# A shift folded into bias columns, and the last two norms dealt out between blocks of products, in a decoder layer on eight cores

**Profiler page.** The page is one execution under the profiler, slowest core; times in us unless marked ns, Lnnn a source line. Parts: engine busy times, 40 slices in busy tenths (PEclk is TensorE's granted clock), DMA queues, the critical chain, the costliest instruction groups (busy, mean ns, idle before and its releaser), DMA issues.

```text
span 976.7 us, 12706 instructions; the slowest of 8 cores (973.0 to 976.7 us)
## 1 busy us (share of the span) xinstructions
PE 867.4 (89%) x4366; PEld 388.3 (40%) x4366; DVE 349.7 (36%) x549; ACT 517.0 (53%) x779; POOL 86.0 (9%) x107
## 2 busy tenths in 40 slices
PE   2486777987999899999898999999999999999995
PEld 1233323432444344443333444444444444444442
DVE  0452648425731641225652222111222221111456
ACT  2155464676778778886667333444333334445542
POOL 5000101211111110123000000000000000000000
PEclk9998879997999999999999999999999999999998
DMA  8993514342100034206809004040042200000224
GB/s 182 167 174 104 141 22 80 84 87 44 33 1 1 1 68 106 87 1 199 146 2 167 4 1 73 14 87 1 1 87 35 53 1 0 1 1 1 88 86 173
DMA packets 13167, 63.49 MB, mean 65 GB/s; under 512 B 1712, under 2 KB 1968, under 8 KB 9392
## 3 DMA queue, kind: packets, MB, share of 16 engines
q0 software_dynamic: 8352, 36.41, 22.6%
q1 hardware_dynamic: 4752, 26.27, 7.8%
HBM read 90.69 MB, written 8.39 MB: 101 GB/s over the span
## 4 chain that ended last, share of the span: by engine, by line
PE 75%; DVE 8%; ACT 8%; issue 5%; DMA 4%; POOL 0%; DVEq 0%; ACTq 0%; POOLq 0%
PE ps L472 65%; PE ps L882 5%; PE ps L835 5%; DMA arena<-win 4%; ACT arena L866 3%; DVE arena L1156 2%; DVE arena L1113 1%; ACT arena L1116 1%; ACT arena L476 1%; DVE arena L530 1%; DVE arena L918 1%; ACT arena L478 1%; DVE arena L484 1%; DVE arena L916 1%; ACT arena L898 1%
## 5 line engine op out<-in xcount | busy, mean ns | idle before, releaser
L472 PE MATMUL ps<-arena 128*128 128x512 bf16 (+3 forms) x3630 | 775.7, 357 | 90.6 <-DMA arena<-wada 32.5
L472 PEld LDWEIGHTS ps<-arena 128*128 128x128 bf16 (+1 forms) x3630 | 324.6, 99 | 495.2 <-issue 171.0
L1147 DVE SCALAR_TENSOR_TENSOR arena<-ps,arena 128x512 f32<-128x512 f32 x128 | 95.2, 750 | 313.6 <-PE ps L472 313.6
L866 ACT ACTIVATE arena<-ps 128x1024 bf16<-128x1024 f32 x158 | 158.9, 1022 | 85.0 <-PE ps L472 39.3
L1134 ACT ACTIVATE arena<-ps 128x512 f32<-128x512 f32 x128 | 76.3, 596 | 213.4 <-PE ps L472 213.4
L835 PE MATMUL ps<-arena 128*128 128x512 bf16 (+1 forms) x320 | 86.5, 352 | 6.6 <-ACT arena L866 4.8
L882 PE MATMUL ps<-arena 128*128 128x512 bf16 (+1 forms) x320 | 87.8, 358 | 2.1 <-DVE arena L498 2.1
L1135 ACT ACTIVATE arena<-arena 128x512 bf16<-128x512 f32 x128 | 80.7, 631 | 11.8
L1016 ACT ACTIVATE arena<-arena 128x512 bf16<-128x512 f32 x56 | 35.3, 631 | 51.5 <-DVE arena L1147 38.9
L874 POOL TENSOR_TENSOR arena<-arena 128x512 bf16<-128x512 f32 x32 | 41.3, 1292 | 217.7 <-ACT arena L873 142.7
L894 DVE COPY arena<-ps 64x512 f32<-64x512 f32 x32 | 22.0, 688 | 74.9 <-PE ps L882 43.2
(11 more groups left out here) (46 smaller groups left out, 278.1 us busy)
## 6 DMA issues: line engine op xcount, KB each, us to landing
arena<-wada POOLq DMA_DIRECT2D x24, 512.0 KB, 8.2
arena<-xt SPq DMA_DIRECT2D x8, 1024.0 KB, 9.5
arena<-xt SPq DMA_DIRECT2D x4, 2048.0 KB, 10.5
arena<-wup POOLq DMA_DIRECT2D x8, 1024.0 KB, 12.7
arena<-wdn POOLq DMA_DIRECT2D x8, 1024.0 KB, 19.1
out<-arena SPq DMA_DIRECT2D x16, 512.0 KB, 2.6
arena<-win POOLq DMA_DIRECT2D x11, 256.0 KB, 40.9
arena<-wo POOLq DMA_DIRECT2D x1, 2048.0 KB, 21.7
```

The lines of the kernel that those rows point to most:

```text
L472: S.op("pe", lambda h: h.matmul(bk(bank, rows, cols), lhsT=lhsT, rhs=rhs, start=start, stop=stop), r=r, w=[bankb[bank]])
L866: S.op("act", lambda h: h.activation(out=PT[p][:, :, c0:c1], in_=PS[:, b0:b0 + 2, c0:c1], func=AF.Exp, scale=sc), r=[bankb[b0], bankb[b0 + ...
L1147: S.op("dve", lambda h, b=b, fb=fb: h.scalar_tensor_tensor(out=X1T[G][:, fb, :], in0=bk(b), scalar=MODCOL[:, 40 + fb:41 + fb], in1=X1T[G][ ...
```

**Starting point.**

| | before |
|---|---|
| time, median of 3 runs | 977.66 us (977.59 to 978.02) |
| time of the profiled execution | 978.23 us |
| span of its slowest core | 976.7 us |
| PE busy | 867.4 us (89%) |
| ACT, DVE, POOL busy | 517.0, 349.7, 86.0 us |
| DMA of the first 122 us, mean of slices of 24 us | 182, 167, 174, 104, 141 GB/s |
| `win` block, `winr`, `wada` block, as landed | 256, 128, 512 KB |
| clock that TensorE was granted, by slices of 24 us, first eight | 9 9 9 8 8 7 9 9 (tenths) |

**Computes.**

```python
D_MODEL, BATCH, SEQ, D_FF = 1024, 8, 2048, 4096
...
def rmsnorm(x, g):
    xf = x.astype(jnp.float32)
    y = xf * lax.rsqrt(jnp.mean(xf * xf, axis=-1, keepdims=True) + EPS)
    return (y * g.astype(jnp.float32)).astype(x.dtype)
...
    for l in range(DEPTH):                                          # DEPTH is 1
        mod = jnp.einsum('bd,de->be', silu_c, w_ada[l]) + b_ada[l]  # (B, 6D)
        sh1, sc1, g1, sh2, sc2, g2 = jnp.split(mod[:, None, :], N_MOD, axis=-1)
        h = rmsnorm(x, norm_mix_g[l]) * (1.0 + sc1) + sh1
        proj = jnp.einsum('bsd,de->bse', h, w_in[l])                # (B, S, 1440)
        y_mla = mla_group(proj[..., :o1], proj[..., o1:o2], proj[..., o2:o3],
                          g_qa[l], w_qb[l], g_kva[l], w_kvb[l])
        y_swa = swa_group(proj[..., o3:o4], proj[..., o4:o5], proj[..., o5:], sinks[l])
        mix = jnp.concatenate([y_mla, y_swa], axis=-1)
        x = x + g1 * jnp.einsum('bse,ed->bsd', mix, w_o[l])
        h = rmsnorm(x, norm_mlp_g[l]) * (1.0 + sc2) + sh2
        u = jnp.square(jax.nn.relu(jnp.einsum('bsd,df->bsf', h, w_up[l])))
        x = x + g2 * jnp.einsum('bsf,fd->bsd', u, w_down[l])
    return rmsnorm(x, final_g)
```

**Change tried.** The shift of the first norm is no longer added to each element of the activations (`x_shift` is gone, and `x_scale` writes the projections' input `HT` itself). Instead the shift, as a bf16 part and the bf16 rest, is multiplied by each block of `w_in` (`bias_cols`, and `bias_v` for the window values), and the sum is added as a bias where each projection leaves PSUM. In the start the `w_in` blocks 0 to 4 are loaded between the two halves of the first eight blocks of `w_ada`; the projections of group 0 are made before the second half of these, and their evacuations (`held`) come after the bias. The squares of `x` have eight buffers of their own and are dealt out apart from their sum. The evacuation of the window values goes from ACT to DVE. `c_norm` and `final` are cut in five parts (the sum, then two of eight blocks at a time), ahead of blocks 3 to 7 of the next group; there are three temporaries in place of two. In the last pass POOL adds the squares of groups 0 to 2, so that one matmul takes the place of eight; for group 3 POOL makes two of the eight last products, and each block is stored alone. The search for buffer addresses is changed to fit the new buffers.

```diff
...
+        SHC, bSHC = tile1("shc", [128, 8, 2], BF16, PH_ALL)
...
-        TK, bTK = [], []
-        for i in range(2):
-            v, b = tile1(f"TK{i}", [128, 512], F32, "a012x")
-            TK.append(v)
-            bTK.append(b)
+        TK = [LATF[:, i, :] for i in range(2)]
+        bTK = bLF
         KPE, bKPE = tile1("KPE", [128, 512], BF16, "a012x")
+        SQX, bSQX = [], []
+        for i in range(8):
+            v, b = tile1(f"SQX{i}", [128, 512], BF16, "sa01")
+            SQX.append(v)
+            bSQX.append(b)
...
-        def x_stat(bank):
-            items = []
-            for k in range(8):
-                def go(k=k):
-                    s = sq_ctr[0] % NSQ
-                    sq_ctr[0] += 1
-                    S.op("act", lambda h: h.activation(out=SQ[s], in_=XT[:, k, :], func=AF.Square),
-                         r=[bXD[k // 4], bXT[k]], w=[bSQ[s]])
-                    mm(bank, None, None, ONESB, SQ[s], k == 0, k == 7, [bONES, bSQ[s]])
-                    if k == 7:
-                        rstd_rows(bank, RX, bRX, D)
-                items.append(go)
-            return items
+        def x_square(k):
+            S.op("act", lambda h: h.activation(out=SQX[k], in_=XT[:, k, :], func=AF.Square),
+                 r=[bXD[k // 4], bXT[k]], w=[bSQX[k]])
+
+        def x_sum(k, bank):
+            mm(bank, None, None, ONESB, SQX[k], k == 0, k == 7, [bONES, bSQX[k]])
+            if k == 7:
+                rstd_rows(bank, RX, bRX, D)
 
         def x_scale(k):
-            S.op("dve", lambda h: h.scalar_tensor_tensor(out=XT[:, k, :], in0=XT[:, k, :], scalar=GC1[:, k:k + 1],
+            S.op("dve", lambda h: h.scalar_tensor_tensor(out=HT[:, k, :], in0=XT[:, k, :], scalar=GC1[:, k:k + 1],
                                                          in1=RX, op0=ALU.mult, op1=ALU.mult),
-                 r=[bXD[k // 4], bXT[k], bRX, bGC1], w=[bXT[k]])
-
-        def x_shift(k):
-            S.op("dve", lambda h: h.tensor_scalar(out=HT[:, k, :], in0=XT[:, k, :], scalar1=MODCOL[:, k:k + 1],
-                                                  scalar2=None, op0=ALU.add),
-                 r=[bXT[k], bMOD[k // 2]], w=[bHT[k]])
+                 r=[bXD[k // 4], bXT[k], bRX, bGC1], w=[bHT[k]])
...
-                        after(st["b"])
+                        if hold[0] is None:
+                            after(st["b"])
+                        else:
+                            hold[0].append(lambda: after(st["b"]))
...
             def swv_after(t):
                 def f(b):
-                    copy_on("act", swv_tile_out(t), bk(b, None, (0, 128)).rearrange("p (a b) -> p a b", a=2, b=64),
-                            [bankb[b]], [bSWV[t]])
+                    S.op("dve", lambda h: h.tensor_tensor(
+                        out=swv_tile_out(t), in0=bk(b, None, (0, 128)).rearrange("p (a b) -> p a b", a=2, b=64),
+                        in1=BIASV.rearrange("p (a b) -> p a b", a=2, b=64), op=ALU.add), r=[bankb[b], bBIASV], w=[bSWV[t]])
                 return f
 
...
+        def pool_sum(acc, bacc, sqs, bsqs, i, n):
+
+            if i == 0:
+                return
+            first = (sqs[0], [bsqs[0]]) if i == 1 else (acc, [bacc])
+            out = (sqs[1], [bsqs[1]]) if i == n - 1 else (acc, [bacc])
+            S.op("pool", lambda h: h.tensor_tensor(out=out[0], in0=first[0], in1=sqs[1], op=ALU.add),
+                 r=first[1] + [bsqs[1]], w=out[1])
+
+        square_items = [(2.0, lambda k=k: x_square(k), None) for k in range(8)]
...
+                        S.op("act", lambda h: h.activation(out=LATF[:, m, :], in_=bk(b), func=AF.Identity, bias=BCOL[:, m:m + 1]),
...
-                    S.op("act", lambda h: h.activation(out=SQ[s], in_=bk(b), func=AF.Square), r=[bankb[b]], w=[bSQ[s]])
+                        S.op("act", lambda h: h.activation(out=QRAW[:, m - 2, :], in_=bk(b), func=AF.Identity,
+                                                           scale=GQKV[:, m - 2:m - 1], bias=BCOL[:, 10 + m:11 + m]),
+                             r=[bankb[b], bCOLS, bBCOL], w=[bQR[m - 2]])
+                    S.op("act", lambda h: h.activation(out=SQ[s], in_=bk(b), func=AF.Square, bias=BCOL[:, m:m + 1]),
+                         r=[bankb[b], bBCOL], w=[bSQ[s]])
...
         first = [4, 5, 6, 7, 0, 1, 2, 3]
-        for i, n2 in enumerate(first):
-            ada_dma(n2, (i + 2) % 8)
-
         def win_dma(blk):
             S.dma("pool", lambda h: h.dma_start(out=WIN[blk].rearrange("p a b -> p (a b)"),
                                                 in_=win_d[blk * 128:(blk + 1) * 128, :]), bWIN[blk], w=[bWIN[blk]])
 
+        for i in range(4):
+            ada_dma(first[i], (i + 2) % 8)
         for blk in (0, 1, 2, 3, 4):
             win_dma(blk)
         S.dma("pool", lambda h: h.dma_start(out=WINR.rearrange("p a b -> p (a b)"), in_=winr_d), bWINR, w=[bWINR])
-        for blk in (5, 6, 7):
-            win_dma(blk)
+        for i in range(4, 8):
+            ada_dma(first[i], (i + 2) % 8)
+        win_dma(5)
...
-        for blk in (8, 9, 10):
+        for blk in (6, 7, 8, 9, 10):
             win_dma(blk)
...
 
         rot0 = Rot([2, 3, 4, 5, 6, 7])
-        xs = x_stat(2)
-        rot0.i = 1
-        for i, n2 in enumerate(first):
-            for f in ada_items(n2, (i + 2) % 8, i % 2):
+        for k in range(8):
+            x_square(k)
+        for i in range(4):
+            for f in ada_items(first[i], (i + 2) % 8, i % 2):
                 f()
             if i == 1:
-                for f in xs:
-                    f()
-            if i == 3:
...
                 for k in range(8):
-                    x_scale(k)
-            if i >= 4:
-                x_shift(2 * n2)
-                x_shift(2 * n2 + 1)
+                    x_sum(k, 2)
...
+        for k in range(8):
+            x_scale(k)
         x_dma(1, [bWIN[10]])
-        ada_dma(8, 0)
-        ada_dma(9, 1)
-
         lats, kvstat, kr, rope, qstat, kp, vp, qp = a_streams(0, rot0)
+        held = hold[0] = []
+        for part in lats + [kr]:
+            for _, f, _ in part:
+                f()
+        hold[0] = None
+        for i in range(4, 8):
+            for f in ada_items(first[i], (i + 2) % 8, i % 2):
+                f()
+
+        sh = MODCOL[:, 0:8]
+        S.op("dve", lambda h: h.tensor_copy(out=SHC[:, :, 0], in_=sh), r=bMOD[0:4], w=[bSHC])
+        S.op("dve", lambda h: h.tensor_tensor(out=SHL, in0=sh, in1=SHC[:, :, 0], op=ALU.subtract), r=bMOD[0:4] + [bSHC], w=[bSHL])
+        S.op("dve", lambda h: h.tensor_copy(out=SHC[:, :, 1], in_=SHL), r=[bSHL], w=[bSHC])
+
+        def bias_cols(blks, bank):
+            for m in blks:
+                for k in range(8):
+                    if m == 10:
+                        mm(bank, (64, 128), (20, 22), WINR[:, k, :], SHC[:, k, :], k == 0, k == 7, [bWINR, bSHC])
+                    else:
+                        mm(bank, None, (2 * m, 2 * m + 2), WIN[m][:, k, :], SHC[:, k, :], k == 0, k == 7, [bWIN[m], bSHC])
+            m0, n = blks[0], len(blks)
+            p0 = 64 if m0 == 10 else 0
+            S.op("dve", lambda h: h.tensor_copy(out=BTMP[p0:128, m0:m0 + n, :], in_=bk(bank, (p0, 128), (2 * m0, 2 * m0 + 2 * n)).rearrange(
+                "p (a b) -> p a b", a=n, b=2)), r=[bankb[bank]], w=[bBTMP])
+            S.op("dve", lambda h: h.tensor_tensor(out=BCOL[p0:128, m0:m0 + n], in0=BTMP[p0:128, m0:m0 + n, 0],
+                                                  in1=BTMP[p0:128, m0:m0 + n, 1], op=ALU.add), r=[bBTMP], w=[bBCOL])
+
+        bias_cols([0, 1, 2, 3, 4], 0)
+        bias_cols([10], 1)
+        S.op("dve", lambda h: h.tensor_tensor(out=BCOL[:, 12:15], in0=BCOL[:, 2:5], in1=GQKV[:, 0:3], op=ALU.mult),
+             r=[bBCOL, bCOLS], w=[bBCOL])
+        for f in held[:5]:
+            f()
+        run_items(kvstat)
+        held[5]()
+        bias_cols([5], 0)
         swk_, swq_, swv_ = swa_streams(0, rot0)
-        for part in lats + [kvstat, kr, qstat] + rope[:2] + [swk_]:
+        for part in [qstat] + rope[:2] + [swk_]:
             run_items(part)
         for part in kp + vp + rope[2:]:
             run_items(part)
         run_items(qp[0])
         run_items(qp[1])
+        for k in range(8):
+            for i, col in enumerate((MODCOL, SHL)):
+                S.op("dve", lambda h, k=k, i=i, col=col: h.tensor_scalar(
+                    out=SHB[:, i, k, :], in0=ONESB, scalar1=col[:, k:k + 1], scalar2=None, op0=ALU.mult),
+                     r=bMOD[0:4] + [bSHL, bONES], w=[bSHB])
+
+        def bias_v(bank):
+            for k in range(8):
+                for i in range(2):
+                    mm(bank, None, (0, 128), SHB[:, i, k, :], WIN[10][:, k, :], k == 0 and i == 0, k == 7 and i == 1,
+                       [bSHB, bWIN[10]])
+            S.op("dve", lambda h: h.tensor_copy(out=BIASV, in_=bk(bank, None, (0, 128))), r=[bankb[bank]], w=[bBIASV])
+
+        ada_dma(8, 0)
+        ada_dma(9, 1)
...
```

(175 more changed lines are left out.)

38 lines of the change are left out of this document (18 added, 20 removed).

**Estimate beforehand.** PE, busy 89% of the span, was taken as the bound, with time moving where it waits or its clock is down. Terms: 5.5 - 6 - 2.5 - 8 - 8 = -19, about 959 us, range 946 to 970.

**Outcome.** New time over old: 0.9889, so faster.

The kernel after took 967.43 us (median of 4 runs, 966.25 to 968.15), beside 977.84 us for the kernel before on the same chip. The ratio is 0.9889, with a 95% interval of 0.9877 to 0.9901, so the change is worth 10.4 us. The profiled execution took 968.15 us, with a span of 966.5 us on its slowest core, core 7. The spans of the other cores run from 960.3 to 965.4 us.

The account below looks back on a forecast made before the run.

Parts of the forecast that it names:

- The output projection: Output projection: evacuations no longer wait behind lumped norms and the clock no longer falls; 8 of 10 us counted as gain.
- 1.8 us of lower clock: Output projection: 40 matmuls after a wait run at lower clock, 1.8 us lost, twice in the stage.
- The start: Start: added loads and ten held evacuations on ACT bring the latents' last square near 58 us, 5.5 us late.
- the last modulation block: Start: loads put ahead shift its feeding of PE from 39.9 us to near 49 us.
- Attention: Attention stages: 6 us less from the squares of x and 2.5 us less from moving the shift off DVE.
- the squares' waits: Attention stages: PE's 8.5 us of waits for the squares of x shrink, counted as 6 us gained.
- DVE, freed of the 32 additions of the shift: First attention stage: 32 shifts leave DVE, window values come; some 4 us less against 1.5 us, 2.5 us net.
- the bias as 1.5 us of matmuls: Attention stages: bias matmuls cost about 1.5 us, set against some 4 us gained on DVE.
- The last pass: Last pass: waits gone, fewer matmuls and shared last products, together 8 us less.
- matmuls saved by adding squares on POOL: Last pass: 21 matmuls of 0.218 us saved, 4.6 us less.
- 2.8 us of waits: Last pass: PE's waits of 2.8 us go.
- 1 us at the end: Last pass: sharing the last products gives 1 us.

**Why the prediction was right in direction and range, and its gain nearly twice the measured one.**

I had forecast 959 us, 946 to 970, and the kernel took 967.4 us in place of 977.8 us. The main cause of the gain is that DVE no longer holds the evacuations of the output projection behind a second norm whose products wait for ACT. That stretch fell by 8.8 us in the median of the cores (50.9 to 42.2 us), and by 11.5 us on the slowest core when the start of the MLP is counted in. The range held because two terms, the start and the output projection, came out near their size and the other two at about half. With the norm dealt out and two temporaries the whole kernel took 964.5 us; with the norm in one lump and only a third temporary added to the kernel before it took 971.8 us.

**The output projection, forecast 8 us less: right in size, half wrong in its reason.** I said that PE waited 6.6 us for evacuations behind the lumped norms, that 1.8 us of lower clock followed twice, and that dealing out would remove this. All of it went: 7.6 us of idle time (1.1 us of it the wait for the MLP's first relu) and 3.9 us of matmul time on the slowest core. But I gave the third temporary no term at all. It takes the waits for ACT out of the lump, and with the start of the MLP counted in it removed 7.0 us alone, where dealing out removed 9.4 us alone and both 9.8 us. That the sum was not harmed by this is luck: the two remove the same wait. And the two falls of the clock were those of the slowest core: on six of the eight cores it fell once, behind the same three waits. The clock is part of this: in the kernel before, 40 matmuls took 10.49 us after a wait of up to 2.4 us, and with waits of 1.0 us in the same places (the third temporary alone) the granted clock of the stretch was 1.00 on all eight cores. The Trainium skill, in "TensorE: Matmul & The Clock Gate", Part 1, says that the clock of TensorE has just two levels, 1.2 and 2.4 GHz, and falls after idleness; the trace agrees on the two levels: 80 matmuls in 17.44 us are 0.22 us each, and twelve in 5.28 us in the first attention stage of the kernel after, at a granted clock of 0.50, are 0.44 us each.

**The start, forecast 5.5 us more: right.** I reasoned that the `win` blocks put ahead of the last four modulation blocks delay the shift, and that ten held evacuations then stand in a row on ACT. On the slowest core the latents' last square came at 56.8 us, where it came at 52.8 us before, and the first attention unit started 4.5 us later (6.4 us in the median of the cores). I had the last modulation block near 49 us: it fed PE at 46.55 us on the slowest core, and at 45.4 to 50.6 us on the eight, median 47.8 us. On every one of them the first attention unit came 23.3 us after it, so the arrival of that block sets the start. Projections that are made early gain nothing while their evacuations must wait for the bias.

**Attention, forecast 8.5 us less, measured 3.9 us less: the step that failed.** I counted 6 us for the squares' waits and 2.5 us for DVE, freed of the 32 additions of the shift. The waits for the squares did fall, from 8.5 to 0.8 us on the slowest core. But DVE was hardly freed: in the attention stages it was busy 171.7 us in place of 173.5 us. The 24 shifts that left had taken 15.3 us, but the scales, which now write bf16, took 22.0 us in place of 19.4 us, the evacuations of the window values came from ACT with 4.7 us, and there are sixteen operations of 128 by 128 that spread the shift over rows, for the bias of the window values. These I passed over. They took 5.66 us, and they stand ahead of the evacuations of the third and fourth query head, so PE waited 7.6 us. With these sixteen operations moved a few entries later the kernel took 961.4 us, 5.6 us less than the kernel after by the ratios, and attention took 382.4 us: 9 us less than before, close in size to what I had forecast for the kernel as it was. I had counted the bias as 1.5 us of matmuls, and left its DVE work out.

**The last pass, forecast 8 us less, measured 4.1 us less: mis-sized.** I counted 4.6 us for matmuls saved by adding squares on POOL, 2.8 us of waits and 1 us at the end. From the third load of MLP weights to the end the median of the cores fell from 379.3 to 375.2 us. Only the matmuls came in: in the last 227.2 us of the slowest core, which are 223.1 us after the change, PE was busy 4.5 us less and idle 0.4 us more. The waits of 2.8 us went, but waits of 1.0, 0.8 and 0.7 us came, behind a square, a POOL sum and a root. And the shared products lost 0.7 us: six on DVE took 6.07 us beside two on POOL, where eight alone took 5.39 us. The Trainium skill, in "GPSIMD Engine Reference", Specifications, says that POOL shares its SBUF interfaces with VectorE and contends with DVE instructions that have two SBUF inputs; these products have two, and the trace agrees, with a mean of 1.08 us each beside POOL against 0.75 us alone.

**The metric is the slowest core.** The stages' medians add up to 11.9 us less, and the time fell by 10.4 us. On core 7 the stage of group 1 ran at a clock of 0.89 where core 2 had 0.96, and its 501 matmuls took 85.68 us in place of 80.00 us. Why core 7 alone fell back is open: both cores ran the same program.

**What stays open.** The old shift and order with the new norms took 964.8 us, 2.2 us below the kernel after by the ratios and 0.7 us below by the median span, so as built the bias columns did not pay, and whether they cost anything is not shown; with the sixteen operations later they do pay, by 3.4 us. The dealt norm with two temporaries was as fast as with three, or faster (964.5 against 967.0 us by the ratios, intervals that overlap); whether anything but scatter is in that was not tried. That the sequence of loads in the start is what costs the 6.4 us is read from the traces, and was not run alone. The squares' buffers were not run alone either, so their share of the gain in attention is not known.

**What to carry to other kernels.**

When work is taken off an engine by turning it into a bias, list what prepares the bias, on every engine, and place it: sixteen small operations in front of two evacuations cost 5.6 us more than they did a few entries later. Before a lump of work is dealt out, see what paces it; if it is two engines that alternate over two buffers, a third buffer can remove most of the same wait (here 7.0 of 9.8 us), and the two gains do not add. A job shared between DVE and POOL is priced by how long both take side by side, not by how many each gets.

**What the runs showed of the hardware that was not expected.**

- POOL beside DVE slowed DVE's products of two SBUF inputs from 5.39 us for eight to 6.07 us for six, and POOL's own took 3.44 us for two, where one of its adds of the same size took 1.16 us at the shortest.
- Sixteen DVE operations of 128 by 128, bf16 to bf16, took 5.66 us in a row, 0.35 us from one start to the next, where each was busy for 0.25 us.
- In the output projection of the kernel before, PE waited three times, 6.6 us in all, on each of the eight cores. On six cores the clock fell after one of the three, on two cores (the slowest is one) after two, and not always after the same: 40 matmuls took 10.49 us after a fall, and 8.81 us where there was none. With waits of at most 1.0 us in the same places (the third temporary alone) it fell on none of the eight.
- Eight cores with the same program and equal data sizes differed by 6.2 us (960.3 to 966.5 us). Cores 7 and 2 differed by 4.1 us in all, and by 4.5 us in the stage of group 1 alone, where the granted clock was 0.89 against 0.96.
